# Value projection by token tiles, scores in three groups, block additions as scalar additions on two engines

**Profile.** One profiled execution on the slowest core, in us unless ns is written; L12 is line 12 of the kernel. 1 busy time (PEld: TensorE's weight loads), 2 busy tenths in 40 slices (PEclk: granted clock), 3 DMA queues, 4 the chain that ended last, 5 costly groups with the idle time before them and its releaser, 6 DMA issues.

```text
span 221.9 us, 3820 instructions; the slowest of 8 cores (221.4 to 221.9 us)
## 1 busy us (share of the span) xinstructions
PE 216.0 (97%) x1462; PEld 134.1 (60%) x1462; DVE 142.7 (64%) x228; ACT 96.1 (43%) x225; POOL 42.6 (19%) x71
## 2 busy tenths in 40 slices
PE   8999999999999999999999999999999999999991
PEld 8888854788887677778887553443443333733341
DVE  5385612863876625442549406899999999994733
ACT  4468302694351745562313100402292978434711
POOL 3000211419940223746001000050000000000000
PEclk9999999999999999999999999999999999999999
DMA  5889995799972160199999999999999999999301
GB/s 138 262 308 336 304 342 190 236 273 331 342 264 96 40 235 12 36 274 309 326 327 356 311 360 352 304 283 345 326 344 342 342 348 330 278 315 335 146 1 47
DMA packets 17298, 57.94 MB, mean 261 GB/s; under 512 B 1920, under 2 KB 2560, under 8 KB 17280
## 3 DMA queue, kind: packets, MB, share of 16 engines
q1 hardware_dynamic: 16560, 56.50, 78.1%
q10 hardware_dynamic: 720, 1.20, 1.8%
HBM read 57.43 MB, written 0.26 MB: 260 GB/s over the span
## 4 chain that ended last, share of the span: by engine, by line
PE 62%; issue 32%; DVE 2%; POOL 2%; ACT 0%; POOLq 0%; DVEq 0%; ACTq 0%
PE bank L1221 10%; PE bank L1430 9%; PE bank L1244 6%; PE bank L1450 6%; PE bank L1460 3%; PE bank L1363 3%; PE bank L1206 3%; PE bank L1208 3%; PE bank L1207 3%; PE bank L1252 3%; PE bank L1258 3%; PE bank L1335 3%; PE bank L1582 1%; DVE acc L1150 1%; POOL rstd_tok L546 1%
## 5 line engine op out<-in xcount | busy, mean ns | idle before, releaser
L1563 PE MATMUL bank<-slot,hT 128*64 128x512 f32 (+1 forms) x192 | 38.9, 559 | 0.0
L1150 DVE SCALAR_TENSOR_TENSOR acc<-slot,hT2h,acc 128x1024 f32<-128x1024 f32 x28 | 34.1, 1280 | 0.0
L1563 PEld LDWEIGHTS bank<-slot,hT 128*64 128x64 f32 x192 | 13.3, 137 | 23.0 <-issue 21.8
L546 POOL TENSOR_TENSOR rstd_tok<-meansq,half_pow 128x6 f32<-128x6 f32 (+2 forms) x3 | 3.6, 1193 | 103.4 <-DVE meansq L1187 68.3
L623 ACT ACTIVATE wh<-slot 128x1024 fp32r<-128x1024 f32 x11 | 11.7, 1061 | 25.7 <-DMA slot<-weights 13.6
L890 DVE TENSOR_TENSOR wl<-slot,wh 128x1024 fp32r<-128x1024 f32 x11 | 14.6, 1332 | 10.8 <-ACT wh L623 10.8
L974 DVE CUSTOM_DVE_ANT_0 prob<-bank,bias 128x512 f32<-128x512 f32 x17 | 10.9, 688 | 12.1 <-PE bank L1335 9.9
L1618 PE MATMUL bank<-slot,aT 128*64 128x512 f32 x76 | 17.2, 597 | 0.0
L1450 PE MATMUL bank<-slot,blk 128*128 128x256 f32 x64 | 17.2, 383 | 0.0
L1150 DVE SCALAR_TENSOR_TENSOR acc_last<-slot,hT2h,acc_last 128x1024 f32<-128x1024 f32 x14 | 17.1, 1280 | 0.0
L573 POOL TENSOR_TENSOR blk<-c,vec 128x256 f32<-128x256 f32 x16 | 14.9, 972 | 6.2 <-ACT c L630 6.2
(11 more groups left out here) (216 smaller groups left out, 371.9 us busy)
## 6 DMA issues: line engine op xcount, KB each, us to landing
slot<-weights SPq DMA_DIRECT2D x101, 512.0 KB, 13.5
xT_s<-xT SPq DMA_DIRECT2D x8, 256.5 KB, 7.1
tab<-positions ACTq DMA_DIRECT2D x1, 673.5 KB, 5.2
slot<-weights SPq DMA_DIRECT2D x2, 256.0 KB, 4.3
x<-x_own SPq DMA_DIRECT2D x1, 256.0 KB, 6.7
fgain<-final_gain SPq DMA_DIRECT2D x1, 256.0 KB, 12.2
out<-result SPq DMA_DIRECT2D x1, 256.0 KB, 2.0
wg<-w_gate ACTq DMA_DIRECT2D x1, 192.0 KB, 8.0
```

Of the source, the lines that this page charges most:

```text
L1150: v_.scalar_tensor_tensor(acc_[:, t, :], tile[:, :], hT2h[:, k, t:t + 1], acc_[:, t, :], ALU.mult, ALU.add).then_inc(halo_mult, 1)
L1563: m = t_.matmul(bank[c % 2][OWN * z:OWN * z + OWN, 0:w], hT2[:, k, :], slots[slot_of(n)[0]][:, col + w * z:col + w * z + w], start=(k == 0 ...
```

**Timings so far.**

- time, median of 2: 224.17 us (223.85 to 224.5)
- the profiled execution: its time, its span: 223.64 us, 221.9 us
- TensorE matmul busy: 216.0 us, 97% of the span
- VectorE, ScalarE, GpSimd busy: 142.7, 96.1, 42.6 us
- TensorE's granted clock, all cores: 0.995 to 0.999
- bytes read from HBM: 57.43 MB

**Task.**

```python
q, kc, vc, ks, vs, kw, vw, gate_logit = split(h @ w_in)        # 512 tokens, D = 1024
def compress(a, pos, w1, w2):                                  # for kc and vc
    blk = a[:, cmp_idx] + pos                                  # windows of 32 tokens, stride 16
    return gelu(blk @ w1) @ w2
o_cmp = softmax(q @ k_cmp - slope * dist) @ v_cmp
o_sel = softmax(q @ ks    - slope * dist) @ vs                 # all 8 blocks are selected at 512 tokens
o_win = softmax(q @ kw    - slope * dist) @ vw
o = g0 * o_cmp + g1 * o_sel + g2 * o_win
x = x + o @ w_out
x = x + conv_glu_mlp(rmsnorm(x)); return rmsnorm(x)
```

**Modification.** The value projection goes token tile by token tile: all four weight tiles for one token tile, then the next. All four high parts are held at once in the six places of `wh` and `wl`, and each low part is written over its weight tile. The scores stand in three groups of 3, 3 and 2 pairs, after the first three token tiles, in six banks instead of four; the halo scores follow the third group. The slots of the four value tiles are refilled only after the last token tile, so the table of places changes: six of eight first compression tiles go to the ring, the next four tiles to the late homes, the next four to the slots of the value tiles. The additions that build the blocks are one operation for each of 32 offsets, with the position as a scalar: 24 on GpSimd, 8 on ScalarE. The scaling of the gates moves on VectorE behind the first six scores.

```diff
+ACT_BLOCKS = 8
-    table = [(n % RING, n - RING if n >= RING else None) for n in range(N_W1 + RING)]
-    free = [(RING + s, None) for s in range(LATE_EARLY)] + [(table[n][0], n) for n in range(N_W1, N_OUT)]
+    table = [(n % RING, n - RING if n >= RING else None) for n in range(N_V + RING)]
+    free = [(RING + s, None) for s in range(LATE_C2)] + [(table[n][0], n) for n in range(N_V, N_W1)]
+    free += [(RING + s, None) for s in range(LATE_C2, LATE_EARLY)]
...
+        v_high = [wh[:, 2, :], wl[:, 2, :], wh[:, 0, :], wl[:, 0, :]]
+        v_low = [at(homes[slot_of(N_V + i)[0] - RING] if slot_of(N_V + i)[0] >= RING else ring + slot_of(N_V + i)[0] * D * 4, f"v_low{i}", [P, D], F32R) for i in range(4)]
...
         def score_bank(n):
-            return (tr[0], tr[1], sc[0], sc[1])[n % 4]
+            if n >= 12:
+                return (tr[0], tr[1], sc[0], sc[1], bank[0])[n - 12]
+            return (tr[0], tr[1], sc[0], sc[1], bank[0 if n > 6 else 2], bank[3])[n % 6]
...
-                for g in range(GROUPS):
-                    for e in range(2):
-                        ms = slice(CJ // 2 * e, CJ // 2 * (e + 1))
-                        window = c2[c][:, g, STRIDE * e:STRIDE * e + T].rearrange("p (n j two) -> p j n two", two=2, n=NC)[:, :, :, 0]
-                        g_.tensor_tensor(blk[:, c, ms, g, :], window, pos[:, ms].unsqueeze(2).broadcast_to([P, CJ // 2, NC]), ALU.add)\
-                            .then_inc(blk_done, 1)
+                for m in range(CJ - ACT_BLOCKS * c):
+                    g_.tensor_scalar(blk[:, c, m, :, :], window(c, m), position(c, m), 1.0, ALU.add, ALU.mult).then_inc(blk_done, 1)
...
+            def blocks_act(first, end):
+                for m in range(CJ - ACT_BLOCKS + first, CJ - ACT_BLOCKS + end):
+                    a.activation(blk[:, 1, m, :, :], window(1, m), ACT.Identity, bias=position(1, m)).then_inc(blk_act, 1)
...
+            blocks_act(0, ACT_BLOCKS // 2)
             high(i_v)
...
+            blocks_act(ACT_BLOCKS // 2, ACT_BLOCKS)
             high(i_v + 1)
+            highs(i_v + 2, i_v + 4)
...
-            act.wait_ge(blk_done, 4 * GROUPS)
+            act.wait_ge(blk_done, 2 * CJ - ACT_BLOCKS)
+            act.wait_ge(blk_act, ACT_BLOCKS)
...
-            exps(0, 12)
             v_tokens(0)
-            exp(12)
+            exps(0, 6)
             v_tokens(1)
-            exp(13)
+            exps(6, 12)
             v_tokens(2)
+            exps(12, PROBS)
             v_tokens(3)
-            exps(14, PROBS)
...
-            lows(i_v)
-            (scaling of the gates, four operations)
+            lows(i_v, i_v + 1)
             keys(1, 0)
...
-            lows(i_v + 1)
+            lows(i_v + 2, i_v + 3)
...
-            masks(0, 2)
-            lows(i_v + 3)
-            masks(2, 10)
+            masks(0, 6)
+            (scaling of the gates, four operations)
+            masks(6, 12)
             factors(0)
-            masks(10, PROBS)
+            masks(12, PROBS)
...
-            pe.wait_ge(k_done, 2)
-            for i in range(4):
-                s = parts(N_V + i)
-                for t in range(TB):
-                    ...
-                    if t == 1:
-                        scores(2 * i)
-                        scores(2 * i + 1)
-            halo_scores()
+            for t in range(TB):
+                ts = slice(t * P, (t + 1) * P)
+                pe.wait_ge(k_done, t + 1)
+                if t >= 2:
+                    pe.wait_ge(masked, (5, 12)[t - 2])
+                for i in range(4):
+                    if t == 0:
+                        wait_low(pe, split_index(N_V + i))
+                    for kk in range(2):
+                        k = 2 * i + kk
+                        cs = slice(512 * kk, 512 * kk + 512)
+                        for h_, w_ in ((hT_h, v_high[i]), (hT_l, v_high[i]), (hT_h, v_low[i])):
+                            m = t_.matmul(bank[t][:, :], h_[:, k, ts], w_[:, cs], start=(k == 0 and h_ is hT_h and w_ is v_high[i]), stop=(k == KT - 1 and w_ is v_low[i]))
+                    if t == TB - 1:
+                        m.then_inc(split_used, 1)
+                if t < TB - 1:
+                    m.then_inc(v_ready, 1)
+                    for i in range(3 * t, min(3 * t + 3, SPAIRS)):
+                        scores(i)
+                if t == TB - 2:
+                    halo_scores()
+            pe.wait_ge(masked, PROBS)
```

More of the change, by code:

```diff
@@ L168, in tile_places @@
 def tile_places():
-    table = [(n % RING, n - RING if n >= RING else None) for n in range(N_W1 + RING)]
-    free = [(RING + s, None) for s in range(LATE_EARLY)] + [(table[n][0], n) for n in range(N_W1, N_OUT)]
+    table = [(n % RING, n - RING if n >= RING else None) for n in range(N_V + RING)]
+    free = [(RING + s, None) for s in range(LATE_C2)] + [(table[n][0], n) for n in range(N_V, N_W1)]
+    free += [(RING + s, None) for s in range(LATE_C2, LATE_EARLY)]
+    free += [(table[n][0], n) if n < len(table) else (free[n - len(table)][0], n) for n in range(N_W1, N_OUT)]
     free += [(RING + s, None) for s in range(LATE_EARLY, LATE)]
-    for n in range(N_END - len(table)):
-        if n >= len(free):
-            used = N_OUT + n - (LATE + N_OUT - N_W1)
+    first, places = len(table), len(free)
+    for n in range(N_END - first):
+        if n >= places:
+            used = N_OUT + n - places
             free.append((table[used][0], used))
@@ L329, in build @@
         assert place[0] - late_p == LATE_PARTS * D * 4
+        ring = place[0]
         slots = [sb(f"slot{s}", [P, D]) for s in range(RING)]
@@ L335, in build @@
         slots += [at(z, f"slot{RING + s}", [P, D]) for s, z in enumerate(homes)]
+        v_high = [wh[:, 2, :], wl[:, 2, :], wh[:, 0, :], wl[:, 0, :]]
+        v_low = [at(homes[slot_of(N_V + i)[0] - RING] if slot_of(N_V + i)[0] >= RING else ring + slot_of(N_V + i)[0] * D * 4, f"v_low{i}", [P, D], F32R) for i in range(4)]
+        assert split_index(N_V) % SPLIT_RING == 2
         bank = [ctx.enter_context(nc.psum_tensor(f"bank{n}", [P, 512], F32)) for n in range(8)]
@@ L347, in build @@
         const_ready, mean_done, rstd_done = sem("const_ready"), sem("mean_done"), sem("rstd_done")
+        blk_act = sem("blk_by_scalar")
         blk_done, bias_done, p_scaled = sem("blk_done"), sem("bias_done"), sem("p_scaled")
@@ L419, in slope, with window, position @@
             return tab[r, C_SLOPE + unit:C_SLOPE + unit + 1]
+        def window(c, m):
+            e, j = divmod(m, CJ // 2)
+            return c2[c][:, :, STRIDE * e:STRIDE * e + T].rearrange("p g (n j two) -> p j g n two", two=2, n=NC)[:, j, :, :, 0]
+        def position(c, m):
+            return vec[:, V_POS + c * CJ + m:V_POS + c * CJ + m + 1]
         def score_rows(n):
@@ L475, in _ @@
                     sp.wait_ge(x_in[2 * n - 4], 16)
-                if before in SPLIT:
+                if before is not None and N_V <= before < N_W1:
+                    wait_used(sp, before)
+                elif before in SPLIT:
                     wait_low(sp, split_index(before))
@@ L566, in blocks @@
                     pool.wait_ge(qT_ready, 2)
-                pos = vec[:, V_POS + c * CJ:V_POS + (c + 1) * CJ]
-                for g in range(GROUPS):
-                    for e in range(2):
-                        ms = slice(CJ // 2 * e, CJ // 2 * (e + 1))
-                        window = c2[c][:, g, STRIDE * e:STRIDE * e + T].rearrange("p (n j two) -> p j n two", two=2, n=NC)[:, :, :, 0]
-                        g_.tensor_tensor(blk[:, c, ms, g, :], window, pos[:, ms].unsqueeze(2).broadcast_to([P, CJ // 2, NC]), ALU.add)\
-                            .then_inc(blk_done, 1)
+                for m in range(CJ - ACT_BLOCKS * c):
+                    g_.tensor_scalar(blk[:, c, m, :, :], window(c, m), position(c, m), 1.0, ALU.add, ALU.mult).then_inc(blk_done, 1)
             def scale(n):
@@ L620, in high @@
                 wait_tile(act, n)
+                if n >= N_V:
+                    act.wait_ge(split_used, split_index(N_KS + 1 if n < N_V + 2 else N_KW) + 1)
+                    a.activation(v_high[n - N_V], slots[slot_of(n)[0]][:, :], ACT.Copy).then_inc(wh_done, 1)
+                    return
                 if i >= SPLIT_RING:
@@ L706, in key_high @@
                 copy(kT_h[b][h][:, :], kT[b][:, h, :]).then_inc(kT_high, 1)
-            act.wait_ge(blk_done, 4 * GROUPS)
+            act.wait_ge(blk_done, 2 * CJ - ACT_BLOCKS)
+            act.wait_ge(blk_act, ACT_BLOCKS)
             for i in range(3):
                 key_high(i)
-            high(i_v + 2)
             key_high(3)
@@ L716, in gelu_tanh @@
                 a.activation(gel2[:, c, :], gel2[:, c, :], ACT.Tanh, scale=GELU_C).then_inc(gel_tanh, 1)
-            high(i_v + 3)
             def v_tokens(t):
@@ L889, in lows @@
                     dve.wait_ge(wh_done, i + 1)
+                    if SPLIT[i] >= N_V:
+                        n = SPLIT[i] - N_V
```

(55 more changed lines are left out.)

**Estimate beforehand.** TensorE was taken to set the end where the change acts. One group of scores less (0.41 us) and one mask wait less (0.24 us) gave 224.17 - 0.65 = 223.5 us, range 222.5 to 224.7.

**Outcome.** About level: a run takes 0.38% less time than it did.

The kernel after took 0.9962 of the time of the kernel before (95% interval 0.9949 to 0.9974), that is 0.85 us less than the 223.96 us that the kernel before took in the median of 42 runs (0.58 to 1.14 us less). The median of all its runs, 224.07 us, is no measure of it, since in many of them one die ran at a lower clock; the ratio leaves these out, and most of the others lie between 222.8 and 223.3 us, around 223.1.

A forecast was written before the change was run, and what follows sets the result against it.

The forecast's parts named there:

- One group of scores less: TensorE's value stage: four groups of scores become three, saving 0.41 us of longer steps around a group.
- The wait for VectorE's masks: TensorE at 75.96 to 76.43 us: one wait for a mask goes, 0.24 us less.
- The halo scores: On TensorE they change their place and keep about the same two switches; no time gained or lost.
- The parts of the value weights: High and low parts, made by ScalarE and VectorE from 60 us, last expected at about 64; off the path.
- The block additions: GpSimd's additions become smaller; they were not on the path, so the freed time brings nothing.
- strongest way to the other side: 24 GpSimd additions at 0.97 us each delay key parts; TensorE waits some 4 us at first scores, about 228 us.
- The weights: Weight transfers restart a little later with less ahead; TensorE never waited for one before and was expected not to.

The follow-up runs named there:

- the kernel with six groups and the shorter tail: Changed kernel with scores in six groups, last six weight tiles transferred only in their first half; 1.0032 of the kernel before.

**Why the prediction was right.**

The direction, the size of the effect and its place were right: 0.65 us less was forecast and 0.85 us (0.58 to 1.14) was measured, all of it in the value stage of TensorE. The main cause is that TensorE changes less often between matmuls of different tile shape, and no longer waits once for VectorE: from the first value matmul to the first transposes of probabilities it took 31.46 us before and 30.53 after, and what comes behind stayed at 125.1 to 125.3 us. The 0.93 us have three parts, and each was measured by itself; they add up to 0.90. The forecast time, 223.5 us, lies 0.4 above the 223.1 of most runs after: some 0.2 because it started from two runs (224.17 us, where 42 have the median 223.96), the rest from two parts that it put too low.

- One group of scores less. The prediction put a group's switches at 0.41 us, from four steps of the timeline that are 0.09 to 0.11 us longer than the usual 0.23. With the same scores in six groups instead of three the stretch grew by 1.23 us, 0.41 a group. This term was right. The Trainium skill, "TensorEngine Tiling (Array Packing)", Key Properties, says that changing the tiling mode drains TensorE. The trace fits this, and puts the price here at about 0.2 us for each way, 0.1 at the switch and 0.1 at the matmul behind it.
- The wait for VectorE's masks. The prediction took only the step in which TensorE stood still, 0.24 us. With the masks put ahead of one low part in the kernel before, the stretch fell by 0.33 us. The term was mis-sized: the step behind the wait was 0.11 us longer too (0.34 us where 0.23 is usual), as it is behind a switch.
- The halo scores. The prediction said that they "change their place and keep about the same two switches". That step failed, and its cost of nothing was 0.16 us. Where they stood before, between the last value matmul and the first compression matmul, they pay a way in and a way out of their own; right behind the third group of scores they share its way out. With them moved back behind the last token tile, the stretch grew by 0.16 us.

What was put off the path stayed there. The parts of the value weights, expected by about 64 us, were ready at 64.0 (core 0), and TensorE waited for none. But two reasons were weaker than they were told.

- The block additions. They were called smaller and their freed time worthless. Each is cheaper (16.5 us for 24, 0.69 each, where 14.9 us for sixteen were 0.93 each), but they take longer together, so GpSimd had no time freed at all. With the old additions put back the stretch was the same 30.53 us: they are no part of the gain. The prediction's strongest way to the other side, additions so slow that the key parts come late, is a real mechanism: with all 32 on GpSimd TensorE waited up to 0.44 us at its first scores. With 24 of them that does not happen. Its sum began the additions at 49.6 us, where they begin at 48.2 to 48.9 in the trace of before, so by its own working the wait would have been 3.3 us and not 4; nothing hangs on this.
- The weights. The prediction expected the transfers to restart later and TensorE never to wait for them. In the traced execution it held, but the room shrank: the value tiles keep their slots longer, about 0.8 MB less are moved between 62 and 95 us, and from there on the transfer engines are busy without a gap. The last weights landed 3.6 to 5.9 us ahead of their use before, and 1.5 to 2.1 us ahead after. On two variants with the same order of transfers TensorE then waited for them: 0.2 to 0.4 us on four cores with the old additions put back, 0.2 to 2.8 us on all eight with all 32 on GpSimd. With 1.5 MB cut from the last tiles the waits of the first were gone. The prediction's range was not hurt, but its argument, no wait before means none after, was no argument about the room.

Open: in some executions a single core is 1 to 3 us late. Three such cores were traced, one of them with the kernel after itself, and each had waited 1.2 to 2.3 us for its input about 10 us into the kernel; two others, with all 32 additions on GpSimd, were late at the end, by waits for weights. Which of the two it was in the executions that were not traced is not known, nor why the input was late, nor why the weights were later with all 32 additions on GpSimd.

**What to carry to other kernels.**

On a TensorE that never stands still, what can be won without removing matmuls is the longer steps between them: list the distances between starts, find those above the rule, and put matmuls of the same tile shape side by side; two small odd stages back to back pay one way out instead of two. The one wait removed here cost more than its length (0.33 us for 0.24), since the first matmul behind it was slow as well. And where buffers are held longer to get this, look at the end of the transfers against the first use of the last tile, before and after: the queue without a gap made up only a small part of what it had lost, and the cost shows only when that room is gone.

**What the runs showed of the hardware.**

**A wait of 2.5 us was followed by a lower clock on one core, and one of 2.8 us on another was not.** In the kernel with all 32 additions on GpSimd, core 4 waited 2.5 us for weights; stretches of the trace, with the granted clock as third column from the right:

```profile
212.50:215.00 2.50, 0.07 (x2) 0.00 (x0) 0.69 (x1) 0.00 (x0) 0.00 (x0) 1.00 0.08 28
215.00:217.00 2.00, 1.92 (x14) 1.52 (x16) 0.00 (x0) 0.00 (x0) 0.00 (x0) 0.78 0.00 0
217.00:219.50 2.50, 2.50 (x13) 1.26 (x9) 0.42 (x1) 0.51 (x2) 0.00 (x0) 0.50 0.00 0
```

The clock was still full during the wait and for about 1 us after work had begun again at 215.09, and then fell to 0.50, the level of 1.2 GHz. The 24 matmuls took 4.42 us, where they took 2.81 on every other core. The wait thus cost 2.5 us and its echo 1.6. But core 6 of the same execution waited 2.8 us at the same place, its clock stayed at 1.00 and its 24 matmuls took 2.81 us. A wait of 2.3 us for input, at about 9 us in the kernel with six groups and the shorter tail, was followed by 0.50 again (12 to 14 us). Ten waits of 0.2 to 0.6 us for the last weights left the clock at 1.00. What decides after a wait of 2 to 3 us is open.

**A GpSimd addition that meets a subtraction of VectorE ends only behind it.** On the page's core after, VectorE makes a low part from two inputs of 128x1024, and the one GpSimd addition that is in flight meanwhile (ns: min/median/max, then the first and the last start, here of one):

```profile
57.30 1.33 DVE L916 TENSOR_TENSOR v_low<-slot,wh 128x1024 fp32r<-128x1024 f32 x1 [0.77 <-ACT wh L639]
```

```profile
L590 POOL TENSOR_SCALAR blk<-c,vec x1: 1506/1506/1506, 57.5 to 57.5; 128x128 f32<-128x128 f32 x1
```

Nineteen of the 24 additions took 0.48 to 0.50 us. The other five took 1.45 to 1.97 us, and each of them overlaps such a subtraction and ends 0.3 to 0.4 us behind its end; it is the same with the long additions of the other seven cores. The Trainium skill, "GPSIMD Engine Reference", Specifications, says that GpSimd's interfaces to SBUF are shared with VectorE, with contention when a VectorE instruction has two inputs in SBUF; the trace agrees. ScalarE's eight additions took 0.50 to 0.53 us each.
